# Moving a depthwise convolution into the gaps of an attention stage, evicting it by DMA, and reordering the projection that follows

### What is the reference?

```python
# NSA_HEADS = 8, CONV_WIDTH = 1024, CONV_KERNEL = 31
z = rms_norm(x, norm_mix) @ w_in
q, kc, vc, ksl, vsl, kw, vw, g, u = split(z)
o_cmp, p_cmp = compressed_attention(q, k_cmp, v_cmp, slopes)
sel_idx = select_blocks(p_cmp, T)
o_slc = selected_attention(q, ksl, vsl, sel_idx, slopes)
o_win = window_attention(q, kw, vw, slopes)
o_nsa = gates[0] * o_cmp + gates[1] * o_slc + gates[2] * o_win

a, b = split(u)
h = a * sigmoid(b)
h = depthwise_causal_conv(h, conv_w, 31) + conv_b
o_conv = silu(layer_norm(h, ln_g, ln_b))                 # over the 1024 channels

x = x + concat([o_nsa, o_conv]) @ w_out                  # 2048 x 2048
x = x + memory_cross_attention(...)
x = x + swiglu(rms_norm(x))
```

### What does the change do?

The convolution's stage is dissolved. Its tap matmuls are issued three at a time between the attention's jobs, from job 36 to 16 jobs before the end, always into PSUM bank 7. One copy per convolution tile takes the whole bank to a staging tile (64 copies of 32 partitions before, now 16 of the whole bank), and four DMAs scatter the phases to the convolution's buffer. Bank 7 was the one of the attention's output transposes; these now take their bank from the three that the scores rotate through. To make room, two of the six weight slots hold convolution output until the projection's attention half is done, the attention's output is written over the queries, and two of the eight probability tiles are tiles used elsewhere before. The residual x is loaded as 32 separate tiles, nine of them when the convolution ends, the others after the attention. The projection runs its attention half for all 1024 tokens (32 chains of 8 matmuls) beside the layer norm's sums and the normalisation, adds it to the residual, and then runs the convolution half alone.

```diff
+        self.wfree = list(range(NSLOT))
+        self.wslot_of = {}
+        self.lent = (4, 5)
+        conv0 = [b[0][0] for b in WBLOCKS].index("conv")
+
         def wissue(upto=10 ** 9):
             while self.wnext_issue < min(upto, len(self.wq)):
                 i = self.wnext_issue
-                if i >= NSLOT and (i - NSLOT) not in self.wreleased:
+                ok = [s for s in self.wfree if i < conv0 or s not in self.lent]
+                if not ok:
                     break
                 n_ = self.wq[i][0] * self.wq[i][1]
-                s_ = i % NSLOT
+                s_ = ok[0]
+                self.wfree.remove(s_)
+                self.wslot_of[i] = s_
...
-        qnT = self.tile(A, "qnT", [128, NH, TQ], BF16)
+        CT = self.scope()
+        qnT = self.tile(CT, "qnT", [128, NH, TQ], BF16)
...
-        Pt = [self.tile(AT, f"Pt{j}", [128, 512], BF16) for j in range(NP_)]
-        Ptb = [self.buf(f"Pt{j}") for j in range(NP_)]
+        Pt = [self.tile(AT, f"Pt{j}", [128, 512], BF16) for j in range(NP_ - 2)] + sqt
+        Ptb = [self.buf(f"Pt{j}") for j in range(NP_ - 2)] + sqtb
         rot_P = Rot(range(NP_))
         rot_S = Rot([0, 1, 6])
         rot_O = Rot([2, 4])
-        rot_T = Rot([7])
...
-        CT = self.scope()
-        catA = self.tile(CT, "catA", [128, 8, TQ], BF16, hi=True)
-        catTb = [[self.buf(f"catT{c}_{t}") for t in range(2)] for c in range(16)]
+        catA = qnT
+        catTb = qnTb + [[self.buf(f"catT{c}_{t}") for t in range(2)] for c in range(8)]
+        assert all(i in self.wfree for i in self.lent)
+        self.free([wslotb[i] for i in self.lent])
+        CV = self.scope()
+        cvp_ = [wslot[i][:, :].bitcast(F32).rearrange("p (c t) -> p c t", c=2) for i in self.lent]
+        cvp_ += [self.tile(CV, f"cv{j}", [128, 2, TQ], F32) for j in range(2)]
+        cvx = lambda ch, tc: cvp_[ch // 2][:, ch % 2, tc * 512:(tc + 1) * 512]
+        cvb_ = [[self.buf(f"cv{c}_{t}") for t in range(2)] for c in range(8)]
+        stg = [self.tile(AT, f"stg{j}", [128, 512], F32) for j in range(2)]
+        stgb = [self.buf(f"stg{j}") for j in range(2)]
...
+        xorder = [(4 * j + dd, tc) for j in range(4) for tc in range(2) for dd in range(4)]
+
+        def xres_load(d, tc):
+            xres[d][tc] = self.tile(G, f"xres{d}_{tc}", [128, 512], F32, hi=True)
+            xrb[d][tc] = self.buf(f"xres{d}_{tc}")
+            dma(SP, xres[d][tc], self.xo[d * 128:(d + 1) * 128, tc * 512:(tc + 1) * 512], w=[xrb[d][tc]])
+
+        cst = {}
+
+        def conv_mm(n, m0, m1):
+            cp, s_ = n // 4, n % 4
+            for q in range(m0, m1):
+                b2, m = q // 9, q % 9
+                bi = 2 * n + b2
+                if bi % 3 == 0 and m == 0:
+                    if cst:
+                        wrel_i(cst["i"])
+                    cst["w"] = wget()
+                    cst["i"] = self.wheld[-1]
+                cw, cwb = cst["w"]
+                Xv = X[:, 2 * cp + b2, s_, :].rearrange("p (s u) -> p s u", s=4)
+                op(PE, lambda: nc.tensor.matmul(bank[7][:, b2 * 256:(b2 + 1) * 256], lhsT=cw[:, bi % 3, m * 128:(m + 1) * 128], rhs=Xv[:, :, m:m + 64], start=(m == 0 and b2 == 0), stop=(m == 8), skip_group_check=True), r=[cwb, Xb], w=[bankb[7]])
+
+        def conv_evac(n):
+            cp, s_ = n // 4, n % 4
+            j = n % 2
+            copy_op(evac_engine(), stg[j][:, :], bank[7][:, :], r=[bankb[7]], w=[stgb[j]])
+            for f in range(NPH):
+                dst = cvp_[cp][s_ * 32:(s_ + 1) * 32, :, :].rearrange("p c (t f n) -> p c t f n", t=2, f=NPH)[:, :, :, f, :]
+                src = stg[j][f * 32:(f + 1) * 32, :].rearrange("p (c t n) -> p c t n", c=2, t=2)
+                dma(SP, dst, src, r=[stgb[j]], pw=[b for c in range(2) for b in cvb_[2 * cp + c]], owner=stgb[j])
+
+        def conv_end():
+            wrel_i(cst["i"])
+            XS.close()
+            self.free([Xb])
+            for d, tc in xorder[0:9]:
+                xres_load(d, tc)
+
+        fill = []
+        for n in range(16):
+            for q in range(0, 18, 3):
+                fill.append(lambda n=n, q=q: conv_mm(n, q, q + 3))
+            fill.append(lambda n=n: conv_evac(n))
+            fill.append(lambda: None)
+        fill.append(conv_end)
...
+            F0, F1 = 36, len(jobs) - 16
+            nf = len(fill)
+            emitted = 0
             for n in range(len(jobs) + L + 2):
                 if n < len(jobs):
                     pjs.append(jobs[n][0]())
+                while fill and n >= F0 and emitted < nf * (n - F0 + 1) / (F1 - F0):
+                    fill.pop(0)()
+                    emitted += 1
...
                             def outT():
-                                tb2 = rot_T.next()
+                                tb2 = rot_S.next()
...
             def mbuild():
-                tb = rot_T.next()
+                tb = rot_S.next()
...
+        self.mark("w_out")
+        for d, tc in xorder[9:]:
+            xres_load(d, tc)
+        catB = self.tile(CT, "catB", [128, 8, TQ], BF16)
...
-        pend = []
-        cw = None
-        for n in range(16):
-            cp, s_ = n // 4, n % 4
-            psi = rot_proj.next()
-            for b2 in range(2):
-                bi = 2 * n + b2
-                if bi % 3 == 0:
-                    if cw is not None:
-                        wrel(1)
-                    cw, cwb = wget()
-                Xv = X[:, 2 * cp + b2, s_, :].rearrange("p (s u) -> p s u", s=4)
-                for m in range(9):
-                    op(PE, lambda: nc.tensor.matmul(bank[psi][:, b2 * 256:(b2 + 1) * 256], lhsT=cw[:, bi % 3, m * 128:(m + 1) * 128], rhs=Xv[:, :, m:m + 64], start=(m == 0 and b2 == 0), stop=(m == 8), skip_group_check=True), r=[cwb, Xb], w=[bankb[psi]])
-            while len(pend) > 0:
-                pend.pop(0)()
-            if cvp:
-                pend.append(cv_stats(*cvp.pop(0)))
-            for f in range(NPH):
-                dstv = cv[s_ * 32:(s_ + 1) * 32, 2 * cp:2 * cp + 2, :].rearrange("p c (t f n) -> p c t f n", t=2, f=NPH)[:, :, :, f, :]
-                srcv = bank[psi][f * 32:(f + 1) * 32, :].rearrange("p (c t n) -> p c t n", c=2, t=2)
-                copy_op(ACT if n % 2 else DVE, dstv, srcv, r=[bankb[psi]], pw=cvb_[2 * cp] + cvb_[2 * cp + 1])
-            if s_ == 3:
-                cvp += [(2 * cp + c, t) for c in range(2) for t in range(2)]
...
-        ln_prep(0)
-        ln_prep(1)
-        lnq = [(tc, ch) for tc in range(2) for ch in range(8)]
-        wA = []
-        wAi = []
-        for j in range(4):
-            wA.append(wget())
-            wAi.append(self.wheld[-1])
-            for dd in range(4):
-                psi = rot_proj.next()
-                wo(psi, wA[j][0], wA[j][1], catA, 0, dd, 0, True, True)
-                ln_chunk(*lnq.pop(0))
-                add_res(psi, 4 * j + dd, 0)
+        chains = [(j, tc, dd) for j in range(4) for tc in range(2) for dd in range(4)]
+        stats = [(ch, tc) for tc in range(2) for ch in range(8)]
+        post = {}
+        for ch in range(8):
+            post.setdefault(10 + ch, []).append(lambda ch=ch: ln_chunk(0, ch))
+            post.setdefault(19 + ch, []).append(lambda ch=ch: ln_chunk(1, ch))
+        post.setdefault(9, []).append(lambda: ln_prep(0))
+        post.setdefault(18, []).append(lambda: ln_prep(1))
+        pend = []
+        wA = None
+        for i, (j, tc, dd) in enumerate(chains):
+            if tc == 0 and dd == 0:
+                if wA is not None:
+                    wrel_i(iA)
+                wA = wget()
+                iA = self.wheld[-1]
+            psi = rot_proj.next()
+            wo(psi, wA[0], wA[1], catA, 0, dd, tc, True, True)
+            while pend:
+                pend.pop(0)()
+            if stats:
+                pend.append(cv_stats(*stats.pop(0)))
+            for fn in post.get(i, []):
+                fn()
+            add_res(psi, 4 * j + dd, tc)
+        wrel_i(iA)
         CV.close()
-        self.free([b for l in cvb_ for b in l] + cvsb + meanb + rstdb + t1b)
-        xres_load(1)
+        self.free([b for l in cvb_ for b in l] + cvsb + meanb + rstdb + t1b + [b for l in qnTb for b in l])
+        for i in self.lent:
+            wslotb[i] = self.buf(f"wslot{i}r")
+        self.lent = ()
+        wissue()
...
-                    if tc == 1:
-                        wo(psi, wA[j][0], wA[j][1], catA, 0, dd, tc, True, False)
-                    wo(psi, wB, wBb, catB, 8, dd, tc, tc == 0, True)
+                    wo(psi, wB, wBb, catB, 8, dd, tc, True, True)
```

More of the change, by code:

```diff
@@ L356, in wget @@
             self.wheld.append(i)
-            s_ = i % NSLOT
+            s_ = self.wslot_of[i]
             shp = self.wq[i]
@@ L363, in wrel_i @@
             self.wreleased.add(i)
+            self.wfree.append(self.wslot_of[i])
             wissue()
@@ L368, in wrel @@
             for _ in range(n):
```

(58 more changed lines are left out.)

### Where does the old version spend its time?

One profiled execution on the slowest core, in us unless ns is written; L12 is line 12 of the kernel. 1 busy time (PEld: TensorE's weight loads), 2 busy tenths in 40 slices (PEclk: granted clock), 3 DMA queues, 4 the chain that ended last, 5 costly groups with the idle time before them and its releaser, 6 DMA issues.

```text
span 1829.6 us, 27580 instructions; the slowest of 8 cores (1820.1 to 1829.6 us)
## 1 busy us (share of the span) xinstructions
PE 1713.2 (94%) x9938; PEld 883.4 (48%) x10082; DVE 686.8 (38%) x1257; ACT 502.6 (27%) x834; POOL 81.5 (4%) x157
## 2 busy tenths in 40 slices
PE   4999999999787788998899999999999999999999
PEld 1374746555666663443344444444444444444444
DVE  2334132011676768223535052432415151423415
ACT  3251253232787854446510000000000000000000
POOL 4000000000000010000000000000000000000000
PEclk8899999999999999999999999999999999999999
DMA  9902368334502097525241634527080725436154
GB/s 148 168 15 46 70 116 139 70 63 78 102 2 49 2 193 128 135 44 99 47 92 23 117 51 88 90 49 120 19 138 12 127 43 96 78 60 109 31 92 184
DMA packets 39987, 152.51 MB, mean 83 GB/s; under 512 B 4080, under 2 KB 12848, under 8 KB 26544
## 3 DMA queue, kind: packets, MB, share of 16 engines
q0 software_dynamic: 21456, 126.00, 39.6%
q1 hardware_dynamic: 18400, 24.75, 5.0%
HBM read 265.92 MB, written 8.45 MB: 150 GB/s over the span
## 4 chain that ended last, share of the span: by engine, by line
PE 84%; DVE 5%; DMA 4%; issue 3%; ACT 3%; POOL 0%; DVEq 0%; ACTq 0%; POOLq 0%
PE psum L1260 17%; PE psum L1258 17%; PE psum L1278 16%; PE psum L457 15%; PE psum L1099 5%; PE psum L464 3%; PE psum L796 3%; PE psum L906 2%; DMA arena<-xk 2%; PE psum L1173 2%; PE psum L1224 1%; DMA arena<-wall 1%; DVE arena L1086 1%; DMA arena<-memk 1%; PE psum L1060 1%
## 5 line engine op out<-in xcount | busy, mean ns | idle before, releaser
L1086 DVE TENSOR_TENSOR arena<-psum,arena 128x512 f32<-128x512 f32 x432 | 298.4, 691 | 136.9 <-PE psum L1099 64.7
L457 PE MATMUL psum<-arena 128*128 128x512 bf16 (+2 forms) x1600 | 313.4, 355 | 9.1 <-DVE arena L504 5.2
L1260 PE MATMUL psum<-arena 128*128 128x512 bf16 x1379 | 316.6, 379 | 1.5
L1258 PE MATMUL psum<-arena 128*128 128x512 bf16 x1379 | 316.4, 379 | 1.5
L1278 PE MATMUL psum<-arena 128*128 128x512 bf16 x1381 | 304.3, 379 | 1.4
L1265 ACT ACTIVATE arena<-psum 128x512 bf16<-128x512 f32 x88 | 52.5, 597 | 824.3 <-PE psum L1258 804.5
L1266 DVE TENSOR_TENSOR arena<-psum,arena 128x512 bf16<-128x512 f32 x88 | 60.9, 692 | 536.2 <-PE psum L1258 423.2
L457 PEld LDWEIGHTS psum<-arena 128*128 128x128 bf16 x1600 | 146.9, 99 | 166.7 <-issue 23.8
L1260 PEld LDWEIGHTS psum<-arena 128*128 128x128 bf16 x1408 | 137.8, 98 | 166.1
L1278 PEld LDWEIGHTS psum<-arena 128*128 128x128 bf16 x1408 | 137.8, 98 | 166.1
L1258 PEld LDWEIGHTS psum<-arena 128*128 128x128 bf16 x1408 | 137.8, 98 | 166.0
(11 more groups left out here) (131 smaller groups left out, 977.8 us busy)
## 6 DMA issues: line engine op xcount, KB each, us to landing
arena<-wall POOLq DMA_DIRECT2D x102, 1024.0 KB, 12.4
arena<-wall POOLq DMA_DIRECT2D x10, 864.0 KB, 10.6
arena<-xk POOLq DMA_DIRECT2D x32, 256.0 KB, 46.4
arena<-xo SPq DMA_DIRECT2D x32, 256.0 KB, 7.3
y<-arena SPq DMA_DIRECT2D x32, 256.0 KB, 2.5
arena<-selscr SPq DMA_DIRECT2D x4, 1024.0 KB, 7.7
arena<-arena SPq DMA_DIRECT2D x16, 144.0 KB, 7.8
arena<-cbf SPq DMA_DIRECT2D x1, 1032.8 KB, 7.0
```

Of the source, the lines that this page charges most:

```text
L457: op(PE, lambda: nc.tensor.matmul(bank[psi][:, 0:n], lhsT=wt[:, kc, cc * 128:(cc + 1) * 128], rhs=rhs(kc), start=(kc == 0), stop=(kc == 15 ...
L1086: op(DVE, lambda: nc.vector.tensor_tensor(out=dst, in0=bank[psi][:, :], in1=dst, op=ALU.add), r=[bankb[psi]], w=[xrb[d][tc]])
L1258: op(PE, lambda: nc.tensor.matmul(bank[pg][:, :], lhsT=wgt[:, kc, cc * 128:(cc + 1) * 128], rhs=h3T[tc][kc // 4][:, kc % 4, :], start=(kc ...
L1260: op(PE, lambda: nc.tensor.matmul(bank[pu][:, :], lhsT=wut[:, kc, cc * 128:(cc + 1) * 128], rhs=h3T[tc][kc // 4][:, kc % 4, :], start=(kc ...
```

### How fast was the old version?

| | |
|---|---|
| time, median of 3 runs | 1832.52 us (1830.14 to 1833.16) |
| time of the profiled execution | 1830.66 us |
| its span, slowest core | 1829.6 us (others 1820.1 to 1828.5) |
| TensorE matmul (PE) busy | 1713.2 us, 94% |
| VectorE (DVE) busy | 686.8 us, 38% |
| ScalarE (ACT) busy | 502.6 us, 27% |
| chain that ended last, by engine | PE 84%, DVE 5%, DMA 4%, issue 3%, ACT 3% |
| all software-queue DMA (weights, x) | 126.00 MB, 39.6% of the 16 engines' span |

### Did it help?

New time over old: 0.9915, so faster.

The kernel after takes 1816.57 us (median of 4 runs, 1815.85 to 1817.51) against 1832.69 us (4 runs, 1830.14 to 1833.16) before: ratio 0.9915, 95% interval 0.9898 to 0.9932, 16.1 us less. The direction was forecast and the time lies in the range, but the gain is 12.4 us smaller than the 28.5 us forecast.

The account below looks back on a forecast made before the run. Attention was bound by no single engine, PE waiting for masks and exponentials; behind it PE set the pace except in the convolution. Sum: 1832.5 - 46.5 (convolution) + 14 (attention) + 4 (projection waits) = 1804 us, range 1788 to 1822.

Parts of the forecast that it names:

- What the change removes: Convolution stage behind attention: 54.0 us go, less 7.5 us for 32 sum matmuls moving into the projection, shortening that part by 46.5 us.
- New waits in the projection: Projection's attention half: VectorE's passes slightly exceed PE's 1.9 us per chain and residual tiles arrive just in time; 4 us.
- That most taps would fit into attention's idle time: Attention: 36.5 us of tap matmuls against 38 us of PE idle time; most fits, but fillers stand at fixed places.
- the growth of attention: Attention: put at 14 us longer, after taking in taps and copies, with transposes now occupying score banks.
- The transposes in the scores' banks: Attention: the prediction said transposes now occupy score banks, with no separate size in its main sum.
- adverse case: Whole kernel: 36.5 us return, copies 5, projection loses some 10, bank waits 5, making 1842 us; slower given 0.06.
- the copies' time on the engines: Attention: ScalarE and VectorE take eight copies each, about 5 us per engine.
- The rival: Attention: PE tied to ScalarE, fillers delay the next scores, all 36.5 us come back; kernel 1842 us; slower given 0.06.

### Why was the prediction right in its direction and too high in its gain?

**What the change removes: right.** The prediction took the convolution's stage at 54.0 us less 7.5 us for the sum matmuls that move. The stage measured 54.7 us and the projection grew by 7.2 us, so 47.4 us went away, against 46.5 forecast.

**New waits in the projection, put at 4 us: they did not come.** The forecast was that VectorE's passes and late residual tiles would hold the projection up. Its growth of 7.2 us is what the 32 moved sum matmuls take. On core 6 PE waited 2.0 us for residual additions there and 1.4 us in a single wait for a square, where the kernel before had 0.5 and 1.6 us. This error was lucky: the missing 4 us, and 0.9 us more that went away than forecast, hide part of the 17 us by which attention was forecast too low (17.2 - 4 - 0.9 = 12.3, the 12.4 us by which the time was missed).

**That most taps would fit into attention's idle time: right, though by how much is less sure.** With 256 of the 288 taps taken out of the changed kernel, 31 us of matmuls, attention became only 10.4 us shorter. TensorE's clock was lower in that kernel (0.94 instead of 0.96 of full speed on core 3), and at an equal clock it could be some 15 us, an estimate. Leaving out the copies out of PSUM as well as their DMAs, rather than the DMAs alone, took a further 2.7 us from attention. Together this is 13.1 us, close to the 14 us given to the growth of attention.

**The step that failed: two costs that the 14 us for attention's growth left without a price.** Attention grew by 31.2 us (193.7 to 224.9), and these two are most of the other 18 us:

- *The transposes in the scores' banks.* The prediction said that they now occupy score banks, but its sum has no term for it; only its adverse case gave bank waits 5 us. The kernel before, changed only so that the transposes share the scores' banks, took 1841.03 us instead of 1831.73 (ratio 1.0045, 1.0017 to 1.0073), with attention 9.6 us longer. Part of this, at most 4.7 us by an estimate, is a lower clock: PE spent 20.4 us of attention at 1.2 GHz instead of 11.0. A bank of the scores must be free again quickly, since the next exponential waits on the scores that go into it. A transpose's bank is freed by a copy that stands in VectorE's or ScalarE's order: for the first mask the copy started 3.1 us after the transposes had, PE stood 1.47 us for it, and ScalarE then 1.33 us (core 2 of that run).
- *The evictions' DMAs behind the mask's.* The prediction counted the copies' time on the engines and not the queue behind them. The scatters share SyncE's queue with the mask's store and loads, which wait for each other for some 14 us. With two staging tiles, a later copy then waits inside ScalarE, up to 8.3 us at a time, with all exponentials behind it. With the scatters left out and the copies kept, attention was 6.2 us shorter; with the mask's transfers moved to GpSimd's queue and all else kept, 5.2 us shorter, and ScalarE's waits, 2.9 to 9.0 us by core, were gone.

The Trainium skill, "DMA: Bandwidth & Descriptors", section "Anatomy of one DMA", says that a DMA's semaphore wait happens on the issuing sequencer before dispatch. The trace agrees: on core 6 of the kernel after SyncE's queue issued nothing between the mask's first half at 594.01 us and its second at 607.31, which waited for the first to land, and the first scatter only at 608.00 us, though its copy was made at 598.82.

**The sum of the causes.** Banks 9.6, taps 10.4, scatters 6.2 and copies 2.7 us are 28.9 of the 31.2 us. The first was measured in the kernel before and the others in the kernel after, so that they may be added is an assumption. With all of them away at once attention took 234.95 us, because the weight loads, no longer held back by the taps, delayed a mask and stopped PE for 35 to 41 us; with that stop subtracted it is 197.5 us (195.0 to 201.6 by core), 3.8 us over the 193.7 of before. These last 2 to 4 us were not isolated: the weight loads that now run beside attention are one candidate, the lower clock around that stop another.

**The main cause of the measured time.** The convolution's stage of 54.7 us was dissolved, of which 7.2 us moved to the projection and 31.2 us came back in attention. About 13 us of that were the price of the work itself; about 16 us (9.6 and 6.2) were paid for where it was put, shared PSUM banks and a shared DMA queue. Hence 16.1 us of gain rather than 28.5.

**The rival.** That PE is in truth tied to ScalarE, so that all the taps' time comes back, fell: a third of it came back, or about half by the estimate at an equal clock. The size of the total return, 31 us, would nearly have looked like it (36.5 us), which is why the taps had to be taken out by themselves.

### What carries over to other kernels?

When work is moved into the idle time of another stage, price the resources that it takes from that stage, and not only its engine time: here sending the transposes through the scores' banks cost 9.6 us, nearly as much as 31 us of added matmuls. A copy that hands its result to a DMA makes an in-order compute engine wait for the DMA queue; before placing it, look at what else that queue does and how long its entries wait for each other. An experiment that removes work also removes what paced the transfers, so read its trace before its time, the granted clock too: the kernel with fewer taps ran at a lower one, which may have hidden part of what the taps cost.

### What did the runs show of the hardware that was not expected?

Transfers on one queue can starve those on another. With the taps, copies and scatters left out, GpSimd's queue loaded the convolution's eleven weight blocks (ten of 864 KB and one of 576 KB) back to back. A 1 MB mask load on SyncE's took 46.4 us beside them instead of 7.8; the DMA engines' busy share was 1.01 and 0.95 in the 20 us stretches from 480 and 500 us. The Trainium skill, "DMA: Bandwidth & Descriptors", section "Queues, rings and completion order", says that an engine of the DMA switches between its queues round-robin, a packet at a time. The profile's counts agree with this, since equal turns are not equal bytes. The whole software queue moved 126.00 MB in 21456 packets, 5.9 KB each, while taking the mask's 4.26 MB off SyncE's queue took 4256 packets off it, 1.0 KB each. If each turn moves as many of the profile's packets on either queue, the mask gets one byte in seven, an estimate. The window of its load (core 2; the last numbers are the clock, the DMA engines' busy share and GB/s) reads:

```profile
486.50:533.00 46.50, 16.13 (x234) 13.69 (x234) 10.73 (x26) 17.79 (x33) 3.92 (x5) 0.71 0.88 157
```

157 GB/s over 46.5 us are 7.3 MB, of which the mask's 1.05 MB are again one in seven. No run varied the size of the packets, so the cause is made likely and not shown.

On some cores PE also stood once or twice, for up to 5.9 us in all, in the second half of attention with nothing that the profile shows to wait for (2.5 us on core 6 of the kernel after, 0.2 us on core 7; 5.9 us in two such waits on core 1 with the mask on GpSimd's queue). Such waits are at most 1.4 us in all on a core of the kernel before, at most 1.0 us with one tap of nine, and up to 3.5 us with no taps at all, so they don't simply follow the number of taps. They are part of the spread of attention between cores, 219.6 to 227.3 us in the kernel after, and their cause was not sought.
